# Four taps of a gated depthwise convolution as TensorE products with diagonals

**Profile.** One profiled execution on the slowest core, in us unless ns is written; L12 is line 12 of the kernel. 1 busy time (PEld: TensorE's weight loads), 2 busy tenths in 40 slices (PEclk: granted clock), 3 DMA queues, 4 the chain that ended last, 5 costly groups with the idle time before them and its releaser, 6 DMA issues.

```text
span 2527.4 us, 43943 instructions
## 1 busy us (share of the span) xinstructions
PE 2352.0 (93%) x16682; PEld 2184.6 (86%) x16682; DVE 1789.3 (71%) x2096; ACT 1384.4 (55%) x1602; POOL 70.5 (3%) x122
## 2 busy tenths in 40 slices
PE   7789999887999998979899997989999999999998
PEld 6689999876899997968799896869999999999997
DVE  5477775636677765865566677567888888888886
ACT  4455654435466563454433345446777777777775
POOL 0100000101000002000000100000000000000000
PEclk9899999999999999989999998999999999999999
DMA  7339999530299994615255561428999999999993
GB/s 249 113 125 370 379 364 331 149 117 21 90 371 365 368 362 122 216 49 178 87 184 176 130 203 47 156 65 291 310 349 359 343 367 341 342 367 342 346 365 142
DMA packets 335754, 609.76 MB, mean 241 GB/s; under 512 B 11217, under 2 KB 267041, under 8 KB 310929
## 3 DMA queue, kind: packets, MB, share of 16 engines
q1 hardware_dynamic: 329696, 590.84, 66.9%
q0 software_dynamic: 5248, 13.25, 2.3%
q10 hardware_dynamic: 560, 2.10, 0.2%
HBM read 605.11 MB, written 1.05 MB: 240 GB/s over the span
## 4 chain that ended last, share of the span: by engine, by line
PE 78%; DVE 13%; ACT 3%; issue 3%; DVEq 2%; POOLq 0%; PEldq 0%; DMA 0%; PEld 0%; POOL 0%; ACTq 0%
PE psum L137 16%; PE psum L139 16%; PE psum L138 16%; PE psum L2227 9%; PE psum L2263 9%; PE psum L2251 2%; DVE weight_ring_rounded L116 2%; DVE h_cf L3124 2%; PE psum L616 1%; PE psum L905 1%; ACT scores L932 1%; PE psum L2780 1%; PE psum L130 1%; PE psum L668 1%; PE psum L1935 1%
## 5 line engine op out<-in xcount | busy, mean ns | idle before, releaser
L1988 DVE TENSOR_TENSOR weight_ring_rounded<-weight_ring,weights_high_rounded 128x2048 fp32r<-128x2048 f32 x264 | 604.2, 2291 | 90.9 <-ACT weights_high_rounded L1983 89.7
L1983 ACT ACTIVATE weights_high_rounded<-weight_ring 128x2048 fp32r<-128x2048 f32 x264 | 504.3, 1913 | 101.3 <-PE psum L139 96.2
L137 PE MATMUL psum<-weights_high_rounded,scores_rounded 128*128 128x256 f32 x1408 | 406.2, 288 | 4.0 <-DVE scores_rounded L2020 4.0
L138 PE MATMUL psum<-weight_ring_rounded,scores_rounded 128*128 128x256 f32 x1408 | 399.1, 283 | 0.0
L139 PE MATMUL psum<-weights_high_rounded,scores_rounded 128*128 128x256 f32 x1408 | 398.9, 283 | 0.0
L2324 DVE TENSOR_TENSOR weight_ring_rounded<-weight_ring,weights_high_rounded 128x2048 fp32r<-128x2048 f32 x128 | 293.0, 2292 | 96.4 <-ACT weights_high_rounded L2319 96.4
L137 PEld LDWEIGHTS psum<-weights_high_rounded,scores_rounded 128*128 128x128 f32 x1408 | 270.2, 192 | 9.1 <-DVE scores_rounded L2020 5.5
L138 PEld LDWEIGHTS psum<-weight_ring_rounded,scores_rounded 128*128 128x128 f32 x1408 | 270.8, 192 | 2.8
L139 PEld LDWEIGHTS psum<-weights_high_rounded,scores_rounded 128*128 128x128 f32 x1408 | 270.5, 192 | 0.0
L2227 PE MATMUL psum<-weights_high_rounded,scores_rounded 128*128 128x256 f32 x1024 | 262.3, 294 | 5.3 <-DVE weight_ring_rounded L2324 2.2
L139 PE MATMUL psum<-weights_high_rounded,xT_rounded 128*128 128x512 f32 (+3 forms) x688 | 261.8, 381 | 0.0
(11 more groups left out here) (579 smaller groups left out, 4187.4 us busy)
## 6 DMA issues: line engine op xcount, KB each, us to landing
weight_ring<-in_moe_w_gate_dram SPq DMA_DIRECT2D x152, 1024.0 KB, 6.3
weight_ring<-in_moe_w_up_dram SPq DMA_DIRECT2D x152, 1024.0 KB, 8.2
weight_ring<-in_moe_w_down_dram SPq DMA_DIRECT2D x152, 1024.0 KB, 8.5
weight_ring<-in_w_in_dram SPq DMA_DIRECT2D x20, 1024.0 KB, 7.3
weight_ring<-in_ffn_w_gate_dram SPq DMA_DIRECT2D x11, 1024.0 KB, 5.3
weight_ring<-in_ffn_w_up_dram SPq DMA_DIRECT2D x11, 1024.0 KB, 5.4
weight_ring<-in_ffn_w_down_dram SPq DMA_DIRECT2D x11, 1024.0 KB, 4.8
weight_ring<-in_w_out_dram SPq DMA_DIRECT2D x8, 1024.0 KB, 5.1
```

The lines of the kernel that those rows point to most:

```text
L137: nc.tensor.matmul(out, lh, rh, start=start, stop=False)
L138: nc.tensor.matmul(out, lh, rl, start=False, stop=False)
L1983: self.c.nc.scalar.activation(ring.high(self.s0 + q, 1, SLOT), ring.view(self.p0 + q, 1, SLOT), ACT.Copy).then_inc(ring.high_ready, 1)
L1988: self.c.nc.vector.tensor_tensor(ring.low(self.p0 + q, 1, SLOT), ring.view(self.p0 + q, 1, SLOT), ring.high(self.s0 + q, 1, SLOT).bitcast( ...
```

**Old kernel.**

| | before |
|---|---|
| median of three executions | 2524.48 us |
| the profiled execution, its own time | 2529.14 us |
| its span in the trace | 2527.4 us |
| TensorE busy, share of the span | 2352.0 us, 93% |
| VectorE busy | 1789.3 us, 71% |
| ScalarE busy | 1384.4 us, 55% |
| granted TensorE clock, mean | 0.974 |
| chain that ended last: TensorE, VectorE, ScalarE | 78%, 13%, 3% |
| taps of the gated channels (lines 3123 and 3124, `h_cf`), VectorE operations | 124 |

**Task.**

```python
def causal_dwconv(x, w, b):
    K, C = w.shape          # 31 taps, 256 channels
    y = lax.conv_general_dilated(x, w[:, None, :], window_strides=(1,), padding=[(K - 1, 0)],
        dimension_numbers=("NWC", "WIO", "NWC"), feature_group_count=C)
    return y + b

def hybrid_mixer(h, w_in, ...):
    z = jnp.einsum("bsd,de->bse", h, w_in)
    m_qk, m_v, m_o, m_i, m_f, c_glu, f_q, f_k, f_v, f_f = jnp.split(z, IN_SPLIT_IDX, axis=-1)
    qk = jax.nn.silu(causal_dwconv(m_qk, mlstm_conv_w, mlstm_conv_b))      # 4 taps, 512 channels
    ...
    a, g = jnp.split(c_glu, 2, axis=-1)
    hc = causal_dwconv(a * jax.nn.sigmoid(g), conf_conv_w, conf_conv_b)    # 31 taps, 256 channels
    hc = jax.nn.silu(layernorm_f32(hc, conf_ln_w, conf_ln_b))
    ...
    hf = forgetting_attention(f_q, f_k, f_v, log_f)
    return jnp.einsum("bse,ed->bsd", jnp.concatenate([hm, hc, hf], axis=-1), w_out)
```

**Modification.** Taps 0, 28, 29 and 30 leave VectorE's list. ScalarE builds eight diagonals of 128x128 (two channel halves times four taps) from the identity and the tap weights, after the sigmoid. A job without weights, `Own(tap_products, "dve", take_taps)`, stands behind the first f_q job and the gating: TensorE multiplies each diagonal with the shifted row of `cf_in` and sums the four taps in PSUM, in f32; VectorE takes the two sums, adds the bias and writes `cf`. The other 27 taps follow with new bounds: 1 to 19 in the projection, 20 to 24 in the forgetting attention (three and two between its units), 25 to 27 in the mLSTM's.

```diff
@@ -3130,9 +3130,40 @@
         convolve(dve, range(ML_K), NT, qk_in, qk, mw, mb)
         dve.drain().then_inc(*convolved.up())
 
+    glu_gated, diagonals = c.sig("blocks_built"), c.sig("cmp_keys")
+    pe_taps = (0, CF_K - 3, CF_K - 2, CF_K - 1)
+    diagonal = c.S[:, :, :, :].rearrange("p a b t -> p (a b t)")[:, 3072:4096].rearrange("p (i x q) -> p i x q", i=2, x=len(pe_taps))
+
     def gate_glu(dve):
         dve.wait_ge(*taken_act.at(4))
-        c.dve(nc.vector.tensor_tensor(cf_in[:, :, cpad:], cf_in[:, :, cpad:], sg[:, :, :], ALU.mult))
+        nc.vector.tensor_tensor(cf_in[:, :, cpad:], cf_in[:, :, cpad:], sg[:, :, :], ALU.mult).then_inc(*glu_gated.up())
+        dve.wait_ge(*glu_gated.now())
+
+    def make_diagonals(act):
+        act.wait_ge(*c.sig("mixer_params_landed").now())
+        for i in range(2):
+            for x, k in enumerate(pe_taps):
+                last = nc.scalar.activation(diagonal[:, i, x, :], c.ident[:, :], ACT.Copy, scale=cw[:, i, k:k + 1])
+        last.then_inc(*diagonals.up())
+
+    def tap_products(pe, banks):
+        pe.wait_ge(*diagonals.at(1))
+        pe.wait_ge(*glu_gated.at(1))
+        pe.wait_ge(*padded.at(1))
+        for i in range(2):
+            for x, k in enumerate(pe_taps):
+                last = nc.tensor.matmul(banks[:, i, 0:TOK], diagonal[:, i, x, :], cf_in[:, i, k:k + TOK],
+                                        start=(x == 0), stop=(x == len(pe_taps) - 1))
+        return last
+
+    def take_taps(r):
+        for i in range(2):
+            last = nc.vector.tensor_scalar(cf[:, i, :], r[:, i, 0:TOK], cb[:, i:i + 1], None, ALU.add)
+            if i == 0:
+                last.then_inc(*step.up())
+        step.up()
+        nc.vector.drain().then_inc(step.sem, 1)
+        return nc.vector.drain()
 
     def taps_glu(k0, k1):
         return lambda dve: convolve(dve, range(k0, k1), 2, cf_in, cf, cw, cb)
@@ -3147,7 +3178,7 @@
         act.wait_ge(*convolved.at(1))
         nc.scalar.activation(qk[:, :, :], qk[:, :, :], ACT.Silu)
 
-    bounds = (0, 4, 8, 12, 16, 22, 26, 28, CF_K)
+    bounds = (1, 4, 8, 12, 16, 20, 23, 25, CF_K - 3)
     glu = [Step("dve", gate_glu)] + [Step("dve", taps_glu(k0, k1)) for k0, k1 in zip(bounds, bounds[1:])]
     more = [
         Rows(c.xs, w, Z_V, HV, "act", cp(vo[:, :, 0:HV])),
@@ -3169,9 +3200,9 @@
         Cols(c.xs, w, Z_GLU, 256, "act", cp(cf_in[:, :, cpad:])),
         decay_rows(0), decay_rows(4),
         Cols(c.xs, w, Z_GLU + 256, 256, "act", lambda r: nc.scalar.activation(sg[:, :, :], r, ACT.Sigmoid)),
-        decay_rows(8),
+        Step("act", make_diagonals), decay_rows(8),
         Step("dve", decay_maxima), more[0], Step("dve", convolve_qk)] + (
-        more[1:2] + glu[:2] + more[2:3] + glu[2:3] + more[3:4] + glu[3:4] + more[4:5] + glu[4:5] + more[5:] + glu[5:6])
+        more[1:2] + [glu[0], Own(tap_products, "dve", take_taps), glu[1]] + more[2:3] + glu[2:3] + more[3:4] + glu[3:4] + more[4:5] + glu[4:5] + more[5:] + glu[5:6])
     adopt(jobs, claims)
 
     @c.block.gpsimd
```

**Effect.** Change in run time: +0.57%.

The changed kernel took 2539.53 us, the median of six executions (2534.06 to 2544.7), beside 2525.47 us for the kernel before (2521.52 to 2527.97, six executions): a ratio of 1.0057, 95% interval 1.0041 to 1.0072. It is slower by 14.1 us.

A forecast was written before the change was run, and what follows sets the result against it. VectorE's last taps were taken to bound the hybrid projection, ScalarE's delayed tail to replace them: 10.2 us later, less 0.8 and 0.6, about 8.8 per layer, 17.5 for two. Predicted 2541 us, range 2533 to 2549.

The forecast's parts named there:

- VectorE's last tap sets the end of the projection, and TensorE and ScalarE have 2 to 5 us of slack.: Hybrid projection: VectorE's last taps end at 1527.6 us and release the attention; earlier-finishing TensorE and ScalarE leave 2 to 5 us.
- products that wait for nothing: Strongest way to the other side: products fit TensorE's slack, VectorE ends last, two layers save 2 x 2.4 us, giving 2519.7.
- VectorE gains 1.6 us in the projection through fewer operations.: Hybrid projection: VectorE runs 40 tap operations in place of 44, at 0.396 us each, saving 1.6 us.
- TensorE idles 6.5 us for the gating.: TensorE's queue behind the first f_q job: products wait from 1499.7 to the gating's end at 1506.2, 6.5 us idle.
- The clock falls, and the products take 6.4 us in place of 3.6.: Eight f32 products on TensorE: about 3.6 us at full clock, about 6.4 with the granted clock falling to 0.50 after idling.
- a clock that does not fall: Case of TensorE's clock staying up after the wait: each layer loses about 6 us, which gives 2537 us.
- ScalarE's tail behind the second f_k job becomes the end of the projection, 7.7 us long and 10.2 us later than VectorE's end was.: Projection's end: ScalarE's chain from copy to last copy takes 7.7 us, to 1537.8 instead of VectorE's 1527.6, 10.2 later.
- The attention gives back 0.8 us through two fewer tap operations and 0.6 us through a better clock at its first scores.: First attention: two fewer tap operations between its units return 0.8 us, a better clock at its first scores some 0.6.
- 8.8 forecast: Net loss of each hybrid layer: 10.2 us later, less 0.8 in the attention and some 0.6 for its first scores.
- its own terms: Sum over both hybrid layers: each loses about 8.8 us, two lose about 17.5 us.

**Why the prediction was right on the sum, and where its steps missed.**

The main cause of the 14.1 us is where the products stand in TensorE's queue. TensorE takes its work in order; the products stand behind the first f_q job (the projection's jobs for the columns of f_q, f_k and f_v come last in it) and wait for VectorE's gating, so all four projection jobs behind them wait too. In each hybrid layer TensorE stood idle for 6.8 us there. With that wait put into the kernel before, and no product added, the kernel took 2535.85 us beside 2524.22. With the products, the diagonals and the take all kept, but the products made of rows that were ready (which leaves the four taps out of the result), it took 2526.57 us, which can't be told from the kernel before. With the products moved behind the second f_k job, it took 2521.31 us.

Step by step (times on the trace's scale are of the second hybrid layer):

- *VectorE's last tap sets the end of the projection, and TensorE and ScalarE have 2 to 5 us of slack.* So it was before the change. For products that wait for nothing the prediction gave 2519.7 us, with VectorE still last. With the products behind the second f_k job the kernel took 2521.31 us, a ratio of 0.999 (0.998 to 0.9999); with the products in their early place, made of rows that were ready, 2526.57 us. In both, ScalarE came out of the projection last, about 1 us behind VectorE: the products used up its slack.
- *VectorE gains 1.6 us in the projection through fewer operations.* This step failed, without a part in the sum. VectorE takes the products' results, and so it waited 6.52 us for them: its last tap ended 27.8 us behind the start of the gating, where it had ended 22.5 us behind it (both by VectorE's timeline). ScalarE's last copy ended still later (1542.26 us, and the last tap 1537.96), which hid it; without that, by these two ends, an estimated 5 us of each layer would have come from VectorE's wait.
- *TensorE idles 6.5 us for the gating.* Measured 6.8 us.
- *The clock falls, and the products take 6.4 us in place of 3.6.* The granted clock was 0.50, that is 1.2 of 2.4 GHz, from the restart at 1511.06 us until beyond 1515, and the products took 6.15 us (5.42 in the first layer). With the idle time filled by other products the clock stayed at 1.00, they took 3.72, and the kernel took 2536.08 us, where the prediction gave 2537 for a clock that does not fall. The Trainium skill, "TensorE: Matmul & The Clock Gate", section "What's actually happening", says that the clock is set by how busy the engine has recently been, with 1.2 and 2.4 GHz as its two states; the trace agrees, with 0.50 and 1.00 in its windows.
- *ScalarE's tail behind the second f_k job becomes the end of the projection, 7.7 us long and 10.2 us later than VectorE's end was.* The tail was 7.7 us (1534.53 to 1542.26), and relative to the gating it ended about 10 us later than VectorE's last tap had, in the chain of waits (1527.6). But the attention's first score operation (VectorE, line 1012) started only 9.1 us later (33.2 us behind the gating, 24.1 before), and 8.6 us later in the first layer: ScalarE's end stands nearer to the attention than VectorE's did. The old last tap ended at 1527.6 and the first score came 2.0 us later; ScalarE's copy ended at 1542.26 and it came 1.1 us later. As a delay of the attention, this term of the sum was too large by 1.1 and 1.6 us.
- *The attention gives back 0.8 us through two fewer tap operations and 0.6 us through a better clock at its first scores.* This step failed. The chain of waits, after the change (start, us, what; line 1003 is the scores of the attention's third unit, line 905 the products with the probabilities, line 3265 the first transposes behind both attentions):

```profile
1542.59 1.91 ACT weights_high_rounded L112
1544.52 1.28 ACT L932
1545.81 1.66 ACT scores L932 x8
...
1549.28 0.42 DVE scores L1003
...
1559.42 1.13 PE psum L905 x8
...
1577.39 0.45 PE psum L3265 x2
```

Before, with line 3234 for the same transposes:

```profile
1535.48 0.39 DVE scores L1003
...
1546.10 2.04 PE psum L905 x8
...
1564.83 0.45 PE psum L3234 x2
```

ScalarE, coming last out of the projection, had its weight rounding (1.91 us), a table load (1.28 us) and exponentials still ahead, and the chain of the attention's start now ran over these; from the first score operation to the third unit's scores it took 5.96 us where it had taken 5.89, fewer tap operations or not. The clock at the first scores fell again: 0.50 from 1544 to 1546 us, after only 2.3 us without work on TensorE. What did come back is about 0.5 us between the third unit's scores and VectorE's split of the next weights, and 0.9 us further on, where the first eight records of products with the probabilities took 1.13 us in place of 2.04, at a clock of 0.76 in place of 0.50. Net 1.2 us, near the 1.4 forecast, but by another way and in this layer alone: in the first layer the same eight records took 1.65 us in place of 1.13, and the attention gave back 0.2 us.

Measured at the first transposes behind both attentions, the first layer lost 8.4 us and the second 8.0 relative to their own gating, against 8.8 forecast. The sum came so near partly by luck, as both the delay of the attention and what it gives back had been put too high; its own terms, 17.5 us on 2524.5, make 2542 us, where it names 2541. Together the layers lost 16.3 us. The span grew by 12.9: the changed execution reached the first gating 2.0 us earlier, and regained 1.8 us between that layer's tail and the second layer's gating, in stages that the change doesn't touch. No run here says why; executions of the changed kernel alone spread over 10.6 us.

The share of the clock, 2.2 us in the first layer and 2.6 in the second up to the first score, is the trace's difference between the changed kernel and the one with the idle time filled. Whether the wait and the products simply add up, the times can't tell (11.6 and 2.4 us alone, 14.1 together, each known to a few us). By the trace of the second layer they don't: up to the first score the wait alone added some 5 us, the products alone took off half a microsecond, and both together added 9.1. The products fit into slack when they come without the wait, and once the wait has used up that slack they add their length.

**What to carry to other kernels.**

Before giving work to an engine with slack, look at the moment when its inputs are ready against the place where it will stand in that engine's queue: slack at the end of a stage doesn't pay for a wait in its middle, because all that stands behind inherits the wait. Put such work as late as its consumer allows, behind what doesn't need it; here that alone turned +14.1 us into -2.9 (2521.31 us beside 2524.22). And trace the end of the stage for each engine, as the engine that comes out last decides which chain the next stage begins with: a saving on the engine that was last before may then be worth nothing.

**What the runs showed of the hardware.**

- An f32 product of 256 columns took 0.45 us (eight in 3.62 us, with rows that were ready) at full clock, and the rounded products of the projection 0.12 us each at the same width. The Trainium skill, "FP8 and Floating Point Precision", section "TensorE Precision Notes", says that true f32 takes four passes through the array; the ratio of 3.8 agrees.
- In the changed kernel the granted clock fell also behind only 2.3 us without work at the end of the projection (1540.26 to 1542.56 us): it was 0.80 in the stretch to 1544 and 0.50 in the next. Yet with TensorE's wait for the gating filled by other products, 0.96 us of idling left it at 1.00.

```profile
1540.40:1542.40 2.00, 0.00 (x0) 1.00 0.45 90
1542.40:1544.00 1.60, 1.44 (x17) 0.80 1.05 376
1544.00:1546.00 2.00, 2.00 (x5) 0.50 0.39 138
```

The rows are TensorE's windows of the changed kernel. The clock was still full when work came back, and fell under it: a short gap was paid for after its end.
